# Half of a row sum moved from VectorE to TensorE in the narrow attention heads of an encoder layer

## The chip, the cores and the metric

The kernel runs on one core of a Trainium2 chip. Its engines each follow a program of their own, in order, and meet by semaphores: TensorE (PE: matrix products and transposes into PSUM; PEld is its weight load), VectorE (DVE), ScalarE (ACT), GpSimd (POOL, which here issues the indirect gathers) and SyncE (SP, which issues most other DMAs). The metric is the device time of one execution in microseconds.

## The reference

One encoder layer is applied to a prompt of 256 rows and a sample of 1024 rows, width 1024. Two parts matter here. First the token mixer (16 heads of 64: eight "A" heads with dilated windows, eight "B" heads with a window of 128), an output projection, and a LayerNorm; h is then made for the second part. Second PEER: each row of h picks 16 of 16384 experts in each of 8 heads, so 128 experts, and

```
u   = expert_down[idx]
act = gelu(einsum('thkd,td->thk', u, hc))
wgt = gate * act
out = einsum('thk,thkd->td', wgt, expert_up[idx])
```

So for each row 128 rows of `expert_up` are gathered, each is multiplied by its own weight, and they are summed. All is float32.

## The kernel before

Rows are worked in tiles of 128, one row to a partition: two tiles of prompt, eight of sample. The phases are: modulation, the prompt's projection and attention, the prompt's retrieval (which experts), the sample's projection, the sample's attention, and the experts of the sample's tiles.

The prompt's PEER rows don't get a phase of their own. They are worked *beside* the sample's projection and attention by the class `SideRows`. In the attention each sample tile i takes two chunks of 12 experts: chunk (0, i), for the prompt's first tile p = 0, and chunk (1, i), for p = 1. For each expert k, POOL gathers 128 rows of `expert_down` (`gather_down`, L264) into a ring of 8 slots and of `expert_up` (`gather_up`, L272) into a ring of 4 slots, 512 KB each. VectorE multiplies a down row by h and sums it to one number (`dot_row`, L288), ACT takes the gelu of 12 numbers (`activate`, L278), VectorE multiplies by the gate (`weigh`, L294), and then VectorE adds each up row, times its weight, to the sum of its tile, `sums[p]`, 1024 columns (`add_row`, L303). Each `add_row` raises `upped`, on which POOL's gather of the row four later waits.

The sample's attention (`attention`, seq = 1) loops over eight tiles; the first and the last are written out, the others run in a hardware loop. Each engine's body goes through 16 heads. Heads h = 0 to 7 are the narrow ones (B, 384 keys wide), heads 8 to 15 the wide ones (A, 1024). For a head TensorE makes the scores (`score_pair`, L1057, for two heads at once, issued in the odd head before the pair), VectorE adds the mask and takes the row's minimum (L920), ACT takes the exponential (L840), TensorE transposes the probabilities (L1066), ACT copies them out of PSUM (L798), TensorE multiplies them with the values (`sum_values`, L1081, one head later), and ACT scales the result by the denominator (`finish_head`, L812, two heads later).

The end of tile i-1 is worked inside the heads of tile i. ACT squares the heads' output in head 1 and takes a root (L826). VectorE normalises in head 2 (`merge`, from L935). TensorE turns the merged rows in head 3 (L1087), ACT copies them (L803). TensorE multiplies by `w_out` in two banks (`mix`, L1100): bank 0 in heads 4 and 5, bank 1 in heads 6 and 7, four of eight matmuls in each head. VectorE reads bank 0 in head 6 and bank 1 in head 8 (`read_mix`, L954), and continues with residual and LayerNorm in heads 8 and 9. POOL makes h2 in head 12, TensorE turns it in head 14.

PSUM is used to the last bank: two score tiles of 1024 columns (two banks each), `turn` (two banks) and two `out` banks. Bank 0 of the mix is the right half of `score[1]`, bank 1 the right half of `turn`; narrow heads need only 384 columns of a score tile. Before scores (8,9), which are wide, TensorE waits (`mix_read`) until bank 0 is read.

In VectorE's body the order within a head is: mask of h; in head 8 the read of bank 1; denominator of h-1; the dots of this head; in head 2 the merge; weigh (heads 0 and 8); the up rows of this head; in head 6 the read of bank 0. Twelve rows over eight heads are spread by `rows_of`: 1, 2, 1, 2, 1, 2, 1, 2. Narrow heads add chunk (1, i-1), wide ones chunk (0, i). The last chunk is added behind the loop.

Of the kernel before, what the change touches and what calls it, by code (L numbers as in the profile page):

```python
# [20 lines left out]
P = 128  # L21
D = 1024
# [18 lines left out]
ALU = mybir.AluOpType  # L41
# [50 lines left out]
def modulation(nc, io, keep):  # L92
# [3 lines left out]
    with ExitStack() as ctx:  # L96
# [30 lines left out]
        @block.sync  # L127
        def _(sp):
            sp.dma_start(keep["ident"][:], io["ident"]).then_inc(keep["ident_loaded"], 16)
            sp.dma_start(c_t[:], io["c_t"]).then_inc(small_in, 16)  # L130
            sp.dma_start(bias[:], io["b_mod"].partition_broadcast(2)).then_inc(small_in, 16)
            for b in range(BUFS):
                sp.dma_start(wm[b][:], w_mod[:, :, b * CH:(b + 1) * CH]).then_inc(w_in_sem[b], 16)
            with sp.Fori(1, NCH // BUFS) as r:
                for b in range(BUFS):

                    sp.wait_ge(row_done, (r - 1) * BUFS + b + 1)
                    hold(sp)
                    sp.dma_start(wm[b][:], w_mod[:, :, bass.ds((r * BUFS + b) * CH, CH)]).then_inc(
                        w_in_sem[b], 16)  # L140
            sp.wait_ge(zeroed, 1)
            for slot in (0, 3, 4, 13):
                sp.dma_start(io["kb"][slot], zeros[:]).then_inc(stored, 16)
                sp.dma_start(io["vb"][slot], zeros[:]).then_inc(stored, 16)

            w_in = io["w_in"].rearrange("(c p) n -> p c n", p=P)
            sp.dma_start(keep["w_in_a"][:, :, 0:VA], w_in[:, :, 0:VA]).then_inc(keep["w_in_first"], 16)
            sp.dma_start(keep["w_in_a"][:, :, VA:], w_in[:, :, VA:2048]).then_inc(keep["w_in_loaded"], 16)
            sp.dma_start(keep["w_in_b"][:], w_in[:, :, 2048:INW]).then_inc(keep["w_in_loaded"], 16)

            sp.wait_ge(mod_ready, 1)
            sp.dma_start(io["mod_rows"], mod[:, 2 * D:6 * D]).then_inc(stored, 16)
            sp.wait_ge(stored, 16 * 9)

        @block.scalar
# [5 lines left out]
        def _(dve):  # L161
# [18 lines left out]
            dve.sem_inc(mod_ready, 1)  # L180
            dve.wait_ge(cols_done, 1)

            chain(nc.vector.tensor_copy(keep["mod_cols"][:], cols[:, 0:4 * DC]))
# [3 lines left out]
        def _(pe):  # L187
            pe.wait_ge(silu_ready, 1)
            with pe.Fori(0, NCH // BUFS) as r:
                for b in range(BUFS):  # L190
                    pe.wait_ge(w_in_sem[b], (r + 1) * 16)
                    pe.wait_ge(row_copied, r * BUFS + b + 1)
                    for c in range(DC):
                        mm = nc.tensor.matmul(rows[b % 2][0:2, :], silu[:, 2 * c:2 * c + 2], wm[b][:, c, :],
                                              start=(c == 0), stop=(c == DC - 1))
                    mm.then_inc(row_done, 1)
# [14 lines left out]
class SideRows:  # L211
# [84 lines left out]

    def add_row(self, dve, p, j, k):
        slot = self.slot(p, k, self.up_ring)
        total = self.keep["sums"][p][:]
        dve.wait_ge(self.up_in[slot], self.landed("up_landed", p, j, k, self.up_ring))  # L300

        dve.wait_ge(self.upped, self.upped_done + self.up_ring + self.row(p, j, k))
        self.nc.vector.scalar_tensor_tensor(out=total, in0=self.up[:, slot, :], scalar=self.wgt[p][:, k:k + 1],  # L303
                                            in1=total, op0=ALU.mult, op1=ALU.add).then_inc(self.upped, 1)
# [260 lines left out]
def attention(nc, io, keep, seq):  # L565
# [12 lines left out]
    PAIRS = SEQS[1][1] // 2  # L578
    CONSTS = 48
    M_AT, TURN_AT, MIX_AT, READ_AT, LN_AT, TAIL_AT, H2_AT = 2, 3, ((4, 5), (6, 7)), (6, 8), 9, 12, 14  # L580
    with ExitStack() as ctx:
# [23 lines left out]
        merged_t = sb("merged_t", [P, DC, P])  # L605
        if side:

            free = keep["w_in_a"][:].rearrange("p c n -> p (c n)").rearrange("p (s d) -> p s d", d=D)
            down, up = free[:, 0:DOWN, :], free[:, DOWN:DOWN + UP, :]
            h2_p = [free[:, DOWN + UP + t, :] for t in range(2)]  # L610
            x_in, heads_raw = free[:, DOWN + UP + 2, :], free[:, DOWN + UP + 3, :]
            earlier = 2 * PAIRS * PROJ_CHUNK
            side_rows = SideRows(nc, keep, sb, ATT_CHUNK, PAIRS * PROJ_CHUNK, (earlier + 4, earlier + 4, 2 * PAIRS),
# [20 lines left out]
        out_ps = [ps(f"out{b}", [P, 512]) for b in range(2)]  # L634

        mix_ps = [score[1][:, 512:1024], turn[:, 4:8, :].rearrange("p k q -> p (k q)")]

# [26 lines left out]
        def rows_of(h):  # L664

            return range(h % 8 * ATT_CHUNK // 8, (h % 8 + 1) * ATT_CHUNK // 8)

        def chunk_before(i, h):
# [74 lines left out]
        def _(pool):  # L743
# [12 lines left out]
            def body(i, first, last):  # L756
                for h in range(HEADS):
# [3 lines left out]
                    for k in rows_of(h):  # L761
                        side_rows.gather_down(pool, io, h // 8, i, k)
                    for k in rows_of(h) if not (first and h < 8) else ():
                        side_rows.gather_up(pool, io, *chunk_before(i, h), k)
# [23 lines left out]
        def _(act):  # L788
# [40 lines left out]
            def body(i, first, last):  # L829
                for h in range(HEADS):  # L830
# [16 lines left out]
                    if not (first and h < 2):  # L847
                        finish_head(*before(i, h, 2))
                    if not first and h == 1:
                        square(i - 1)  # L850
                    if not first and h == READ_AT[1] + 1:
                        root(i - 1)
                    if not first and h == H2_AT + 1:
                        after_h2(i - 1)

            def root(j):
# [29 lines left out]
        def _(dve):  # L886
# [37 lines left out]
            def denominator(i, h):  # L924
# [5 lines left out]
                nc.vector.reciprocal(r_den[:, h:h + 1], den[:, h:h + 1]).then_inc(den_ready, 1)  # L930

            def merge(j):

# [44 lines left out]
            def body(i, first, last):  # L978
                for h in range(HEADS):
# [14 lines left out]
                    if side:  # L994
                        if not (first and h < 8):
                            if h % 8 == 0:
                                side_rows.weigh(dve, chain, *chunk_before(i, h))
                            for k in rows_of(h):
                                side_rows.add_row(dve, *chunk_before(i, h), k)
                    if seq == 0 and first and h >= 8:  # L1000
# [33 lines left out]
        def _(pe):  # L1034
            ident = keep["ident"]
            pe.sem_inc(summed, 2)
            pe.sem_inc(h2_turned, 1)

            def score_pair(i, h):
# [55 lines left out]
            def mix(j, c, lo, hi):  # L1095
# [7 lines left out]
                if hi == DC:  # L1103
                    mm.then_inc(mixed, 1)

            def turn_h2(j, g):
                pe.wait_ge(h2_ready, j + 1)
# [4 lines left out]
            def body(i, first, last):  # L1112
                g0 = i * HEADS
                for h in range(HEADS):
                    if h % 2 and h + 1 < HEADS:
                        if not first and h + 1 == BH:
                            pe.wait_ge(mix_read, i * 2 - 1)
                        score_pair(i, h + 1)
                    elif h % 2 and not last:
# [16 lines left out]
                    if not first and h == H2_AT:  # L1136
                        turn_h2(i - 1, g0 + h + 2)

            score_pair(0, 0)
# [273 lines left out]
def experts(nc, io, keep):  # L1413
# [13 lines left out]
    with ExitStack() as ctx:  # L1427
# [36 lines left out]
        stat_ready, rooted, y_ready, y_stored = sem("stat_ready"), sem("rooted"), sem("y_ready"), sem("y_stored")  # L1464
        w_query_rest = sem("w_query_rest")
        block = ctx.enter_context(nc.Block())
# [218 lines left out]
        def _(pe):  # L1685
# [16 lines left out]
            rt.query(pe, 0, 0, 1)  # L1702
            pe.wait_ge(w_query_rest, 32)
            for m in range(1, AHEAD):
# [121 lines left out]
```

## Time and profile before

| | us |
|---|---|
| median of three runs | 4356.67 |
| their lowest and highest | 4354.19, 4360.95 |
| the profiled execution | 4351.26 |
| its span | 4349.4 |
| mean granted TensorE clock | 0.919 |

The profile is of one execution. Its page gives each engine's busy time; other views cut the span into stretches, list waits by who waited for whom, or print instructions in order of time. Where a group line says "x8" it has joined eight records. A line ending in [a <-b] says that the engine stood idle for a us before it and what released it. PEclk is the granted clock of TensorE, 1.00 being 2.4 GHz.

### The profile page before, as it was taken

Reading aid. Unit: us, or ns where it says so; the run is one execution under the profiler, and the core shown is the slowest. Engines: PE = TensorE matmul, PEld = TensorE weight load, DVE = VectorE, ACT = ScalarE, POOL = GpSimd, SP = SyncE. Lnnn points to the kernel's source line nnn. Section 1 sums busy time; section 2 is a strip of 40 time slices with the busy share of each in tenths; the row PEclk is TensorE's granted clock in tenths of the full one; section 3 lists DMA queues with packets and bytes.
Section 4 is the critical chain, followed back from the end, with each engine's and each line's share of the span. In section 5 each row is a group of like instructions: output and inputs, shape, how many; then the busy total and the mean of one; then the engine's idle time right before and its main releaser. Section 6 shows DMA issues by size and latency. Waiting matters only on the chain. (4 is left out here: it accounts for less than half of the span.)

```text
span 4349.4 us, 36790 instructions
## 1 busy us (share of the span) xinstructions
PE 3414.3 (79%) x10274; PEld 1713.8 (39%) x10274; DVE 3048.0 (70%) x7017; ACT 800.6 (18%) x1604; POOL 2673.5 (61%) x2632
## 2 busy tenths in 40 slices
PE   7866599566667763888888888888888888888877
PEld 1435354344444542333333333343333333333333
DVE  1237677688888867777777777777777777777774
ACT  0232111344444431111011011111111011111100
POOL 0000156566666634777777777777777777777775
PEclk9888799688888876999999999999999999999999
DMA  9320588988877767999999999999999999999998
GB/s 330 119 115 25 196 290 307 341 294 289 283 281 282 290 224 267 416 419 417 418 415 414 415 416 415 415 416 414 415 418 412 411 415 412 412 420 417 410 410 324
DMA packets 436080, 1500.23 MB, mean 345 GB/s; under 512 B 47316, under 2 KB 67796, under 8 KB 433620
## 3 DMA queue, kind: packets, MB, share of 16 engines
q0 software_dynamic: 368640, 1342.34, 78.5%
q1 hardware_dynamic: 51928, 128.60, 7.9%
q10 hardware_dynamic: 15360, 27.53, 1.7%
q8 instruction: 63, 1.03, 0.1%
q14 instruction: 89, 0.73, 0.0%
HBM read 1464.96 MB, written 33.33 MB: 344 GB/s over the span
## 5 line engine op out<-in xcount | busy, mean ns | idle before, releaser
L1696 PE MATMUL e_acc<-e_up,e_diag 128*128 128x512 f32 x4096 | 1950.6, 622 | 331.5 <-DMA e_up<-in_up,e_idx 229.3
L1599 DVE CUSTOM_DVE_ANT_0 e_down<-e_down,e_h_ps 128x1024 f32<-128x1024 f32 x1024 | 1244.0, 1219 | 666.9 <-DMA e_down<-in_down,e_idx 664.9
L1696 PEld LDWEIGHTS e_acc<-e_up,e_diag 128*128 128x128 f32 x4096 | 760.9, 195 | 1481.0 <-issue 814.6
L1526 POOL DMA_INDIRECT e_up<-in_up,e_idx x1024 | 1006.5, 983 | 332.4 <-issue 277.3
L1526 POOL DMA_INDIRECT e_down<-in_down,e_idx x1024 | 988.6, 965 | 354.6 <-issue 240.4
L272 POOL DMA_INDIRECT w_in_a<-in_up,a_idx_up x192 | 215.1, 1120 | 259.8 <-DVE sums L303 207.6
L546 PE MATMUL p_acc<-w_in_a,p_h1t 128*128 128x512 f32 x640 | 282.9, 601 | 44.7 <-DVEq L467 44.7
L1066 PE MATMUL a_turn<-ident_sb,a_prob 128*128 128x128 f32 x784 | 143.3, 322 | 192.7 <-ACT a_prob_t L798 161.0
L1239 ACT ACTIVATE e_gate_e<-e_best,e_neg_b 128x16 f32<-128x16 f32 x64 | 19.7, 307 | 1459.1 <-DVEq L1292 1459.1
L264 POOL DMA_INDIRECT w_in_a<-in_down,a_idx_down x192 | 230.2, 1199 | 75.0 <-issue 52.0
L303 DVE SCALAR_TENSOR_TENSOR sums<-w_in_a,a_wgt,sums 128x1024 f32<-128x1024 f32 x192 | 259.3, 1350 | 12.7 <-DMA w_in_a<-in_up,a_idx_up 4.5
L288 DVE CUSTOM_DVE_ANT_0 w_in_a<-w_in_a 128x1024 f32<-128x1024 f32 x192 | 243.7, 1291 | 12.0 <-DMA w_in_a<-in_down,a_idx_down 5.3
L1204 PE MATMUL e_q_ps<-w_in_a,e_h2t 128*128 128x256 f32 x1024 | 237.4, 386 | 16.4 <-DMA e_iota<-in_iota 16.4
L752 POOL TENSOR_TENSOR a_merged<-a_x,a_rows 128x1024 f32<-128x1024 f32 x10 | 26.2, 2616 | 329.9 <-DVE a_x L975 315.3
L1204 PEld LDWEIGHTS e_q_ps<-w_in_a,e_h2t 128*128 128x128 f32 x1024 | 198.6, 194 | 70.9 <-issue 29.2
L1066 PEld LDWEIGHTS a_turn<-ident_sb,a_prob 128*128 128x128 f32 x784 | 100.1, 162 | 279.5 <-issue 145.0
L546 PEld LDWEIGHTS p_acc<-w_in_a,p_h1t 128*128 128x128 f32 x640 | 121.9, 193 | 191.4 <-issue 191.4
L840 ACT ACTIVATE a_prob<-a_prob,a_neg_m 128x384 f32<-128x384 f32 (+2 forms) x160 | 129.7, 811 | 247.6 <-DVE a_neg_m L920 247.6
L1081 PE MATMUL a_out<-a_v_a,a_prob_t 128*128 128x128 f32 x1088 | 161.7, 310 | 0.9 <-ACT a_prob_t L798 0.9
L1081 PEld LDWEIGHTS a_out<-a_v_a,a_prob_t 128*128 128x128 f32 x1088 | 155.5, 226 | 1.3 <-ACT a_prob_t L798 1.2
L1615 DVE TENSOR_TENSOR e_diag<-ident_sb,e_wgt 128x1024 f32<-128x1024 f32 x128 | 151.5, 1224 | 2.3
L1057 PE MATMUL a_score<-a_k_t,a_q_t 64*128 64x512 f32 (+1 forms) x288 | 86.9, 725 | 48.9 <-DVE a_neg_m L920 47.1
(208 smaller groups left out, 3373.9 us busy)
## 6 DMA issues: line engine op xcount, KB each, us to landing
wm<-in_w_mod SPq DMA_DIRECT2D x12, 2048.0 KB, 9.1
w_in_a<-in_w_in SPq DMA_DIRECT2D x4, 4096.0 KB, 18.9
e_down<-in_down,e_idx POOLq DMA_INDIRECT x1024, 9.7
e_up<-in_up,e_idx POOLq DMA_INDIRECT x1024, 9.7
w_in_a<-in_w_query SPq DMA_DIRECT2D x1, 8192.0 KB, 26.6
p_xt<-in_x_t SPq DMA_DIRECT2D x10, 512.0 KB, 3.3
scratch_qt<-p_qk_t ACTq DMA_DIRECT2D x10, 512.0 KB, 3.0
a_q_t<-scratch_qt SPq DMA_DIRECT2D x20, 256.0 KB, 6.3
```

What stands on the lines that cost most here:

```text
L264: pool.indirect_dma_start(self.down[:, slot, :], None, io["down"], bass.IndirectOffsetOnAxis(ap=self.idx_down[p][:, k:k + 1], axis=0)).the ...
L272: pool.indirect_dma_start(self.up[:, slot, :], None, io["up"], bass.IndirectOffsetOnAxis(ap=self.idx_up[p][:, k:k + 1], axis=0)).then_inc( ...
L288: self.nc.vector.tensor_tensor_reduce(self.down[:, slot, :], self.down[:, slot, :], self.h2[p], 1.0, 0.0, ALU.mult, ALU.add, self.dots[p][ ...
L303: self.nc.vector.scalar_tensor_tensor(out=total, in0=self.up[:, slot, :], scalar=self.wgt[p][:, k:k + 1], in1=total, op0=ALU.mult, op1=ALU ...
L546: mm = nc.tensor.matmul(acc[c][:, 0:w], h1t[b][:, k, :], rhs, start=(k == 0), stop=(k == DC - 1))
L1066: mm = nc.tensor.transpose(turn[:, k, :], prob[h % 2][:, k * P:(k + 1) * P], ident[:])
L1081: mm = nc.tensor.matmul(out_ps[h % 2][:, 0:P], prob_t[h % 2][:, k, :], v, start=(k == 0), stop=(k == n - 1))
L1204: mm = nc.tensor.matmul(self.q_ps[:, 0:self.QW], self.h2t[:, k, :], w_query[:, k, bass.ds(e * self.QW, self.QW)], start=(k == 0), stop=(k ...
L1526: pool.indirect_dma_start(ring, None, table, bass.IndirectOffsetOnAxis(ap=index, axis=0)).then_inc(landed, 16)
L1599: nc.vector.tensor_tensor_reduce(row, row, h2_ps[:], 1.0, 0.0, ALU.mult, ALU.add, dots[n % 2][:, s:s + 1]).then_inc(dotted, 1)
L1615: nc.vector.tensor_tensor(diag[n % 2][:, at, :], ident[:].unsqueeze(1).to_broadcast([P, TOPK // 2, P]), wgt[:, at].unsqueeze(2).to_broadca ...
L1696: mm = nc.tensor.matmul(acc[t % 2][:, c * 512:(c + 1) * 512], diag[n % 2][:, s, :], up[:, r % RING, c * 512:(c + 1) * 512], start=n % PH = ...
```

## The change

In the narrow heads, for chunk (1, i-1), each up row is split at column 512. VectorE adds only the right 512 columns. For the left 512, ACT makes a diagonal matrix of the row's 128 weights (the identity, scaled by partition), and TensorE multiplies it with the gathered row and accumulates 12 such products in `half_ps`, the right half of `score[0]`. In head 6 VectorE adds this bank to the left half of `sums[1]`.

Around it: the 12 rows are spread over the narrow heads as 2, 2, 2, 2, 2, 1, 1, 0 (`ups_of`), for POOL, VectorE and TensorE; ACT makes two diagonals in each of heads 0 to 5, in six buffers; POOL's gather also waits until TensorE is done with the slot (`half_added`), from row 4 of the chunk on and for the first four rows of the wide heads' chunk; TensorE's scores (8,9) also wait until VectorE has read `half_ps` (`half_read`). TensorE does the half rows of a head at that head's end. The wide heads' rows and the chunk behind the loop stay on VectorE whole. Elsewhere four semaphores are cleared and one is reused by another name, so that four new ones are free.

```diff
-    def add_row(self, dve, p, j, k):
+    def add_row(self, dve, p, j, k, cols=slice(0, D)):
         slot = self.slot(p, k, self.up_ring)
-        total = self.keep["sums"][p][:]
+        total = self.keep["sums"][p][:, cols]
...
-        self.nc.vector.scalar_tensor_tensor(out=total, in0=self.up[:, slot, :], scalar=self.wgt[p][:, k:k + 1],
+        self.nc.vector.scalar_tensor_tensor(out=total, in0=self.up[:, slot, cols], scalar=self.wgt[p][:, k:k + 1],
                                             in1=total, op0=ALU.mult, op1=ALU.add).then_inc(self.upped, 1)
...
+        half_ps = score[0][:, 512:1024]
...
+        def ups_of(h):
+
+            if h >= 8:
+                return rows_of(h)
+            per_head = (2, 2, 2, 2, 2, 1, 1, 0)
+            at = sum(per_head[:h])
+            return range(at, at + per_head[h])
+
+        def half_row(i, k):
+
+            return (i - 1) * ATT_CHUNK + k
+
+        def half_row_ahead(i, h, k):
+
+            if h < 8:
+                return half_row(i, k - UP) if k >= UP else None
+            return half_row(i, ATT_CHUNK + k - UP) if k < UP else None
...
-                    for k in rows_of(h) if not (first and h < 8) else ():
+                    for k in ups_of(h) if not (first and h < 8) else ():
+                        half = half_row_ahead(i, h, k)
+                        if half is not None and not first:
+                            pool.wait_ge(half_added, half + DIAGS + 1)
+                            hold(pool)
                         side_rows.gather_up(pool, io, *chunk_before(i, h), k)
...
+                    if side and not first and AT_DIAG <= h < AT_DIAG + 6:
+                        for k in range((h - AT_DIAG) * 2, (h - AT_DIAG) * 2 + 2):
+                            diagonal(i, k)
                     if not first and h == 1:
                         square(i - 1)
...
+            def diagonal(i, k):
+
+                act.wait_ge(weighed, i)
+                act.wait_ge(half_added, half_row(i, k) + 1)
+                nc.scalar.activation(diag[k % DIAGS][:], keep["ident"][:], ACT.Copy,
+                                     scale=side_rows.wgt[1][:, k:k + 1]).then_inc(diag_ready, 1)
...
+            def add_half(i):
+
+                dve.wait_ge(half_added, half_row(i + 1, 0) + DIAGS)
+                total = keep["sums"][1][:, 0:HALF_D]
+                chain.then(nc.vector.tensor_tensor(total, total, half_ps, ALU.add))
+                dve.sem_inc(half_read, 1)
...
-                            for k in rows_of(h):
-                                side_rows.add_row(dve, *chunk_before(i, h), k)
+                            if h == 0:
+                                dve.sem_inc(weighed, 1)
+                            for k in ups_of(h):
+                                side_rows.add_row(dve, *chunk_before(i, h), k,
+                                                  slice(HALF_D if h < 8 else 0, D))
+                            if h == HALF_AT:
+                                add_half(i)
...
+            def half_up(i, k):
+
+                slot = side_rows.slot(1, k, UP)
+                pe.wait_ge(diag_ready, half_row(i, k) + 1)
+                pe.wait_ge(side_rows.up_in[slot], side_rows.landed("up_landed", 1, i - 1, k, UP))
+                nc.tensor.matmul(half_ps, diag[k % DIAGS][:], up[:, slot, 0:HALF_D],
+                                 start=(k == 0), stop=(k == ATT_CHUNK - 1)).then_inc(half_added, 1)
...
                         if not first and h + 1 == BH:
                             pe.wait_ge(mix_read, i * 2 - 1)
+                            if side:
+                                pe.wait_ge(half_read, i)
                         score_pair(i, h + 1)
...
                     if not first and h == H2_AT:
                         turn_h2(i - 1, g0 + h + 2)
+                    if side and not first and h < 8:
+                        for k in ups_of(h):
+                            half_up(i, k)
```

## Rows read from the trace of the kernel before

**Rows 1.** The page, section 1: busy time, share of the span, instructions.

```profile
PE 3414.3 (79%) x10274; PEld 1713.8 (39%) x10274; DVE 3048.0 (70%) x7017; ACT 800.6 (18%) x1604; POOL 2673.5 (61%) x2632
```

**Rows 2.** Table by stage (columns in its first line): the attention's tiles 1 to 7.

```profile
core 0: us, PE busy (x) PEld busy (x) DVE busy (x) ACT busy (x) POOL busy (x), PEclk, DMA share, GB/s
905.00:1637.50 732.50, 492.98 (x2476) 344.58 (x2474) 601.12 (x1034) 321.96 (x612) 424.03 (x360) 0.83 0.76 272
```

**Rows 3.** The same table within tile 3, cut at heads 4, 6, 8 and 9.

```profile
1069.17:1094.50 25.33, 14.01 (x78) 11.53 (x78) 19.59 (x43) 15.12 (x32) 16.88 (x15) 0.80 0.98 376
1094.50:1106.90 12.40, 9.33 (x31) 5.67 (x32) 8.73 (x18) 4.05 (x11) 9.73 (x9) 0.72 0.83 271
1106.90:1118.07 11.17, 11.17 (x46) 5.79 (x46) 9.42 (x19) 5.72 (x13) 3.86 (x4) 1.00 0.87 330
1118.07:1129.07 11.00, 5.96 (x30) 3.53 (x28) 7.45 (x15) 1.82 (x4) 5.81 (x6) 0.91 0.80 258
1129.07:1171.47 42.40, 28.99 (x180) 22.27 (x180) 42.05 (x63) 20.73 (x33) 27.88 (x23) 0.86 0.67 222
```

**Rows 4.** VectorE's waits, 925 to 1640: total us, times, longest.

```profile
DVE a_prob L920 <- PE a_score L1057: 24.3, 12, 3.7
DVE a_merged L954 <- PE a_turn L1100: 23.3, 7, 5.1
DVE a_sq L935 <- ACT a_sq L826: 12.6, 6, 2.4
```

**Rows 5.** VectorE's timeline in heads 6 to 8 (start us, us, instruction, idle before).

```profile
1106.91 0.62 DVE L920 CUSTOM_DVE_ANT_0 a_prob<-a_score,a_mask_b,a_neg_sink 128x384 f32<-128x384 f32 x1 [3.58 <-PE a_score L1057]
...
1111.40 0.69 DVE L954 TENSOR_TENSOR a_merged<-a_score,a_rows 128x512 f32<-128x512 f32 x1 [1.26 <-PE a_score L1100]
1112.46 0.62 DVE L920 CUSTOM_DVE_ANT_0 a_prob<-a_score,a_mask_b,a_neg_sink 128x384 f32<-128x384 f32 x1 [0.37 <-DVE a_merged L954]
...
1115.55 2.60 DVE L303 SCALAR_TENSOR_TENSOR sums<-w_in_a,a_wgt,sums 128x1024 f32<-128x1024 f32 x2
...
1122.33 0.69 DVE L954 TENSOR_TENSOR a_merged<-a_turn,a_rows 128x512 f32<-128x512 f32 x1 [3.04 <-PE a_turn L1100]
```

**Rows 6.** TensorE's timeline in heads 3 to 8.

```profile
1096.47 1.97 PE L1087 MATMUL a_turn<-ident_sb,a_merged 128*128 128x128 f32 x8 [3.08 <-ACT a_prob_t L798]
1099.54 0.90 PE L1066 MATMUL a_turn<-ident_sb,a_prob 128*128 128x128 f32 x3 [1.10 <-ACT a_merged_t L803]
1100.23 1.48 PE L1081 MATMUL a_out<-a_v_b,a_prob_t 128*128 128x128 f32 x6
1101.52 4.41 PE L1100 MATMUL a_score<-w_out_sb,a_merged_t 128*128 128x512 f32 x8
...
1112.19 3.60 PE L1100 MATMUL a_turn<-w_out_sb,a_merged_t 128*128 128x512 f32 x8
1115.72 1.99 PE L1057 MATMUL a_score<-a_k_t,a_q_t 64*128 64x512 f32 x8
...
1118.69 3.60 PE L1100 MATMUL a_turn<-w_out_sb,a_merged_t 128*128 128x512 f32 x8
1123.32 1.06 PE L1066 MATMUL a_turn<-ident_sb,a_prob 128*128 128x128 f32 x8 [1.03 <-DVEq L956]
```

**Rows 7.** The mix's first bank over the whole run: ns min/median/max, first and last start.

```profile
L1100 PE MATMUL a_score<-w_out_sb,a_merged_t x160: 592/592/1192, 242.1 to 1619.0; 128*128 128x512 f32 x160
```

**Rows 8.** ACT's scaled copies of a head's output, in the same view.

```profile
L812 ACT ACTIVATE a_heads_out<-a_out,a_r_den x160: 309/314/321, 195.2 to 1587.2; 128x64 f32<-128x64 f32 x160
```

**Rows 9.** VectorE's timeline at the merge of head 2.

```profile
1085.19 0.17 DVE L935 TENSOR_SCALAR a_sq<-a_sq 128x2 f32<-128x2 f32 x1 [2.06 <-ACT a_sq L826]
```

**Rows 10.** The table by stretches again: two with a low clock.

```profile
1075.00:1081.00 6.00, 4.50 (x24) 3.87 (x25) 5.62 (x11) 3.65 (x10) 3.39 (x3) 0.72 1.03 421
...
1096.40:1102.00 5.60, 4.43 (x18) 3.88 (x19) 5.57 (x12) 2.68 (x8) 4.39 (x4) 0.50 0.82 273
```

**Rows 11.** The up gathers between 1069 and 1125: time from issue to landing.

```profile
DMA to landing us min/median/max: 4.6/6.2/9.9
```

More of the change, by code:

```diff
@@ L141, in _ @@
             sp.wait_ge(zeroed, 1)
+            sp.sem_clear(zeroed)
             for slot in (0, 3, 4, 13):
@@ L153, in _ @@
             sp.wait_ge(stored, 16 * 9)
+            sp.sem_clear(stored)
         @block.scalar
@@ L181, in _ @@
             dve.wait_ge(cols_done, 1)
+            dve.sem_clear(cols_done)
+            dve.sem_clear(exped)
             chain(nc.vector.tensor_copy(keep["mod_cols"][:], cols[:, 0:4 * DC]))
@@ L188, in _ @@
             pe.wait_ge(silu_ready, 1)
+            pe.sem_clear(silu_ready)
             with pe.Fori(0, NCH // BUFS) as r:
@@ L579, in attention @@
     CONSTS = 48
+    DIAGS = 6
+    AT_DIAG = 0
+    HALF_D = D // 2
+    HALF_AT = 6
     M_AT, TURN_AT, MIX_AT, READ_AT, LN_AT, TAIL_AT, H2_AT = 2, 3, ((4, 5), (6, 7)), (6, 8), 9, 12, 14
@@ L606, in attention @@
         if side:
+            weighed, diag_ready = sem("weighed"), sem("diag_ready")
+            half_added, half_read = sem("half_added"), sem("half_read")
             free = keep["w_in_a"][:].rearrange("p c n -> p (c n)").rearrange("p (s d) -> p s d", d=D)
@@ L611, in attention @@
             x_in, heads_raw = free[:, DOWN + UP + 2, :], free[:, DOWN + UP + 3, :]
+            diag = [sb(f"diag{b}", [P, P]) for b in range(DIAGS)]
             earlier = 2 * PAIRS * PROJ_CHUNK
@@ L1037, in _ @@
             pe.sem_inc(h2_turned, 1)
+            if side:
+                pe.sem_inc(half_added, DIAGS)
             def score_pair(i, h):
@@ L1117, in body @@
                             pe.wait_ge(mix_read, i * 2 - 1)
+                            if side:
+                                pe.wait_ge(half_read, i)
                         score_pair(i, h + 1)
@@ L1464, in experts @@
         stat_ready, rooted, y_ready, y_stored = sem("stat_ready"), sem("rooted"), sem("y_ready"), sem("y_stored")
-        w_query_rest = sem("w_query_rest")
+        w_query_rest = keep["ident_loaded"]
         block = ctx.enter_context(nc.Block())
@@ L1702, in _ @@
             rt.query(pe, 0, 0, 1)
-            pe.wait_ge(w_query_rest, 32)
+            pe.wait_ge(w_query_rest, 16 + 32)
             for m in range(1, AHEAD):
```

## The prediction

> **What bounds the kernel now.** I read the page first. VectorE is busy 70% of the span and TensorE 79%, so neither bounds it throughout [rows 1]. The table by stage comes next: the seven tiles of the sample's attention that the change touches lie between 905 and 1637.5, 732.5 us, and the experts behind them are not edited. In that stretch VectorE is busy 601 us and TensorE 493 [rows 2]: VectorE leads, but not by much.
>
> The third table cuts one such tile (i = 3, 102.3 us, from 1069.17 to 1171.47) at the heads [rows 3]. Its first four rows are the narrow heads and the mix, the fifth the wide heads from 9 on. There VectorE is busy 42.05 of 42.40 us: only less VectorE work shortens them, and the change takes none there. In heads 0 to 3 it is busy 19.6 of 25.3 us, in heads 4 and 5 8.7 of 12.4, in heads 6 and 7 9.4 of 11.2, in head 8 7.5 of 11.0. TensorE is busy 11.17 of 11.17 in heads 6 and 7. The waits of VectorE over the stage name who is late [rows 4]: TensorE with scores (24.3 us) and with the second mix (23.3), ACT with the square roots (12.6). So in the narrow heads, the only place of the edit, TensorE and a chain through ACT hold VectorE, not the reverse. In VectorE's timeline [rows 5] the mask of head 6 waits 3.58 us for its scores and the second mix read 3.04 us for the mix. In TensorE's [rows 6] everything from the turn of the merged rows at 1096.47 to the second mix's end near 1122.3 follows itself but for 1.10 us: for 26 us TensorE is the bound.
>
> **What the change takes off VectorE.** 12 rows a tile go from 1024 columns to 512. Two full ones take 2.60 us [rows 5], 1.30 each. No half row stands in the trace; the nearest of 512 columns, with an operand in PSUM, is the mix read at 0.69 us [rows 5]. A row saves 0.6 us, 12 save 7.2. The added read of the bank is of the mix read's kind: 1.06 us from its start to the next instruction, its own wait included (1111.40 to 1112.46) [rows 5]. Net 6.1 us a tile, 43 for seven.
>
> **What it adds to TensorE.** A row becomes one matmul of 128x128 by 128x512. The mix has this shape: 8 matmuls a tile and bank, ten tiles, and 160 records [rows 7], so a matmul has two records; four matmuls, "x8", take 3.60 us at full clock [rows 6], 0.90 us each. Whoever takes the 592 ns of one record for a matmul gets a third too little. 12 rows cost 10.8 us a tile: 1.8 in each of heads 0 to 4, 0.9 each in 5 and 6.
>
> **What it adds to ACT.** 12 diagonals of 128 columns. The nearest row is the scaled copy of 64 columns, 314 ns [rows 8]; I take 0.3 us each, since neighbours on ACT overlap a little, bounds 0.2 and 0.45: 3.6 us a tile. Four stand before the square of head 1, on whose root VectorE already waits 2.06 us [rows 9]: two of these fall into ACT's wait for TensorE's values, the other two (0.6 us) are on the path. The rest lies in ACT's waits for masks.
>
> **Heads 0 to 5, step by step.** In heads 0 to 3 VectorE does 8 half rows (5.2 us) where it did 6 full ones (7.8). Of the 2.6 saved, 1.3 lies after the merge, which itself is 0.6 late, so head 4's mask is some 0.6 us earlier, unless the pair of scores (4,5) holds it, which now stands behind half rows 4 and 5 (1.8 us, at half clock 3.6). From the turn of the merged rows on TensorE does four half rows (6 to 9). Rows 6 and 7 lie beside ACT's copy of the turned rows, where TensorE waits 1.10 us now [rows 6]: 0.7 remains, plus 1.8 for rows 8 and 9: +2.5. Against it stands the clock. The granted clock is 0.50, the 1.2 GHz level, from 1096.4 to 1102 [rows 10], after TensorE had stood for 3.08 us [rows 6]. Eight transposes took 1.97 us there against 1.06 at 1123.32, and four mix matmuls 4.41 against 3.60 [rows 6]. With half rows in heads 2 and 3 TensorE stands less, and up to 2.8 us of that can come back: 0.9 on the turn, 0.8 on the mix, and by the ratio 1.06 to 1.97 about 0.4 on head 4's turn and 0.7 on its values. Together -0.6 + 2.5 - (0 to 2.8), so -0.9 to +1.9. I take +0.9, which gives the clock a third.
>
> **Heads 6 to 8: the new wait.** VectorE's read of the bank in head 6 waits for half row 11, which TensorE makes at the end of its own head 6, behind that head's probabilities, values and the first half of the second mix. Now the mix read starts at 1111.40 and the mask of head 7 at 1112.46, while TensorE works on that half mix to 1115.7 (1112.19 + 3.60, less overlap). Behind the new wait VectorE has queued the first mix read, the mask of head 7 and all that follows. TensorE's head 7 begins with scores (8,9), which wait for that mask, for the first mix read and for the bank read. So the engines, side by side before, now take turns: TensorE ends half row 11 at 1115.7 + 1.8 (rows 10 and 11) = 1117.5; VectorE needs 1.06 (bank), 1.06 (mix read), 0.62 (mask) and about 0.1 of signals, 2.85 in all; the pair (8,9) starts at 1120.35 where it was 1115.72: **+4.6 us**. From there to the second mix read it is 6.61 us as before (1115.72 to 1122.33) with TensorE as bound. The two full rows that head 7 loses (2.6 us) only make VectorE's wait there longer. Behind the second mix read VectorE has the same work as before, so the delay stays.
>
> Sum: 0.9 + 4.6 = 5.5 us. On top come two unknowns: the stand of 2.85 us before scores (8,9) may halve the clock, as the one of 3.08 did and the one of 1.03 before 1123.32 did not (0 to 3 us), and the ring (0 to 1). I take 0.5 for both: **6.0 us a tile, 42 us in all**; bounds of a tile 3.7 and 10.
>
> **Gathers.** POOL's gather of row k+4 now waits for TensorE's half row k too, and the down gathers of the next head are queued behind it. Issue to landing takes 6.2 us (4.6 to 9.9) [rows 11]. Rows 8 and 9 wait for half rows 4 and 5, near 1093, so they land near 1100 and hold VectorE some 3 us in head 4. Their cover is the 3.58 us that VectorE waits anyway before head 6's mask; without it they would cost those 3 us. The DMA share in heads 0 to 3 is 0.98 [rows 3]: two more rows there can only land later, never earlier. The last chunk's rows, behind the loop, stay whole. Semaphores cleared and reused elsewhere are a few instructions outside loops: I count nothing, since no wait gets another partner.
>
> The profiled execution took 4351.26 us, span 4349.4; with the sum 4393. It lies 5.4 us under the median of the three runs, 4356.67, and the forecast is a median: 4356.7 + 42 = **4399 us**.
>
> **Rivals.** *VectorE is the bound and TensorE has room* (15%). For it: 601 busy us against 493. If all of the 6.1 us counted: 4356.7 - 43 = 4314; if the new wait ate half, 4335. It decides if half row 11 is done when VectorE comes to the bank; VectorE comes at 1110.1 now (1111.40 less its wait of 1.26) [rows 5], and TensorE's half mix ends 5.6 us after that, which is why I give it little.
> *The clock stays up through the narrow heads* (15%). Half rows among the transposes carry TensorE over its stands. The stretch 1075 to 1081 has 0.72 [rows 10]: full clock would save 6.0 x 0.28 = 1.7 us there, and 1.9 of the 2.8 above are left: 6.0 - 3.6 = 2.4, times 7: 4374 us. Against it: these stands come from ACT's chain, which the change lengthens.
> The Trainium skill, "TensorE: Matmul & The Clock Gate", Part 4: PE-mode transpose, says that transposes don't count as activity the way matmuls do. By it half rows would lift the clock where only transposes ran, so it backs this rival; the eight transposes at 1123.32, at the warm duration behind a mix, neither show nor refute it.
> *Ring and clock both bite* (10%). Half rows 4 and 5 at half clock hold scores (4,5), and the stand in head 7 cools TensorE for 3 us: 10 us a tile, 4427.
> *The forecast* (60%): own range 4382 to 4418.
>
> **Range and chances.** 4352 to 4426 leaves out most of the first rival and half of the third: 2 in 10. A measurement here tells about 0.2%, 8.7 us, from no change. Faster: the first rival but its edge, 0.12. Same: that edge, 0.03, and a third of the second, 0.05. Slower: 0.80.
>
> **What would show it.** Right: a wait of the bank read for TensorE of 6 us or more in each tile; TensorE idle near 2.8 us before scores (8,9); the second mix read 4 to 7 us later, counted from the mask of head 6; tiles of 107 to 110 us; the wide heads still 42.4; VectorE busy 40 us less, TensorE 75 more. Wrong: a tile under 102 us, or a bank read that waits under 2 us; a half row far from 0.90 us; over 2 us a tile of TensorE waiting for rows to land, which would give the ring what I give the new wait; a change in the experts' 2711 us.

## The result, and the profile after

The changed kernel takes 4404.06 us (median of four runs, 4402.29 to 4404.57) against 4356.7. It is slower by 47 us; 4399 was forecast. The ratio is 1.0112, 95% interval 1.0099 to 1.0125. Ratios and intervals here and below are estimated over all runs, so they can differ by 0.1% from the quotient of two medians. The profiled execution took 4402.29 us, its span is 4400.5.

The page, section 1, beside [rows 1]:

```profile
span 4400.5 us, 37644 instructions
PE 3477.0 (79%) x10442; PEld 1734.4 (39%) x10442; DVE 3012.7 (68%) x7024; ACT 824.2 (19%) x1688; POOL 2657.8 (60%) x2632
```

VectorE lost 35 us of work and TensorE gained 63. The experts behind the attention take nearly what they took: 2714.0 us from 1686 on, against 2711.5. So the loss lies in the seven tiles. Tile 3, to be held against [rows 3], looks so (first the stretch and its length, then busy times; the cuts are here: weigh of head 0, mask of head 4, of 6, of 7, second mix read):

```profile
core 0: us, PE busy (x) PEld busy (x) DVE busy (x) ACT busy (x) POOL busy (x), PEclk, DMA share, GB/s
1086.48:1108.70 22.22, 14.27 (x66) 9.27 (x66) 16.32 (x40) 15.00 (x37) 10.18 (x11) 0.92 0.86 311
1108.70:1122.17 13.47, 11.51 (x39) 6.37 (x40) 7.40 (x18) 5.12 (x15) 8.35 (x8) 0.87 0.83 279
1122.17:1134.79 12.62, 10.60 (x38) 5.42 (x36) 4.03 (x9) 1.47 (x5) 6.96 (x8) 1.00 1.00 382
1134.79:1142.27 7.48, 6.57 (x25) 3.17 (x25) 4.28 (x11) 6.07 (x12) 2.47 (x2) 1.00 0.81 289
```

Between masks 6 and 7 VectorE works 4.03 of 12.62 us. The table below puts tile 3 of several kernels side by side, in us after VectorE's weigh of head 0 (L294 before, L299 after), as the start times in the timeline of VectorE give them (before: 1073.41 is zero).

| kernel | mask 4 | mask 6 | mask 7 | second mix read | next weigh |
|---|---|---|---|---|---|
| before | 21.09 | 33.50 | 39.05 | 48.92 | 102.31 |
| after | 22.22 | 35.69 | 48.31 | 55.79 | 108.71 |
| VectorE's part alone | 19.34 | 30.46 | 36.00 | 45.88 | 99.37 |
| TensorE's part alone | 21.35 | 34.95 | 40.50 | 52.09 | 105.81 |
| no read of the bank | 22.58 | 36.10 | 41.64 | 53.23 | 108.40 |
| half rows ahead of the mix | 22.36 | 35.95 | 45.13 | 53.08 | 106.71 |
| before, four dots moved | 21.10 | 33.50 | 39.04 | 48.91 | 98.84 |

Up to mask 6 the tiles of some runs differ by a microsecond and more, so here are means over tiles 2 to 6, read in the same way. "Tile" is the time from one weigh of head 0 to the next.

| kernel | up to mask 6 | mask 6 to second mix read | tile |
|---|---|---|---|
| before | 33.7 | 15.4 | 102.2 |
| after | 35.9 | 20.1 | 109.3 |
| VectorE's part alone | 31.0 | 15.4 | 100.7 |
| TensorE's part alone | 34.5 | 17.1 | 105.6 |
| read in head 7 | 36.7 | 18.4 | 108.4 |
| half rows ahead of the mix | 36.8 | 17.1 | 107.3 |
| no read of the bank | 36.6 | 17.1 | 108.1 |
| no ring | 33.8 | 21.3 | 108.8 |
| no diagonals | 35.7 | 20.1 | 109.2 |
| before, four dots moved | 33.6 | 15.4 | 98.9 |

After against before: 2.2 us are lost up to mask 6, 4.7 from there to the second mix read, and next to nothing in the wide heads (53.4 and 52.9 us here, 53.0 and 53.3 in the mean). The spans differ by 51.1 us. Tile 1 gives 5.5 of them, tiles 2 to 6 give 7.1 each, and tile 7 gives 9.8 up to its second mix read. Tile 7 loses more, 1.5 us of it since its stand before scores (8,9) halved TensorE's clock:

```profile
1574.53 3.67 PE L1116 MATMUL a_score<-a_k_t,a_q_t 64*128 64x512 f32 x8 [2.71 <-issue]
```

The same four matmuls take 1.99 us in tiles 1 to 6 and in every tile of before.

VectorE's timeline around head 6, beside [rows 5]:

```profile
1119.76 0.75 DVE L308 SCALAR_TENSOR_TENSOR sums<-w_in_a,a_wgt,sums 128x512 f32<-128x512 f32 x1 [1.92 <-DMA w_in_a<-in_up,a_idx_up]
1122.17 0.62 DVE L965 CUSTOM_DVE_ANT_0 a_prob<-a_score,a_mask_b,a_neg_sink 128x384 f32<-128x384 f32 x1 [1.67 <-PE a_score L1116]
...
1132.81 0.69 DVE L981 TENSOR_TENSOR sums<-sums,a_score 128x512 f32<-128x512 f32 x1 [7.94 <-PE a_score L1170]
1133.73 0.69 DVE L1006 TENSOR_TENSOR a_merged<-a_score,a_rows 128x512 f32<-128x512 f32 x1 [0.24 <-DVE sums L981]
1134.79 0.62 DVE L965 CUSTOM_DVE_ANT_0 a_prob<-a_score,a_mask_b,a_neg_sink 128x384 f32<-128x384 f32 x1 [0.37 <-DVE a_merged L1006]
...
1142.27 0.69 DVE L1006 TENSOR_TENSOR a_merged<-a_turn,a_rows 128x512 f32<-128x512 f32 x1 [3.16 <-PE a_turn L1159]
```

The bank read (L981) waits 7.94 us for the last half row, and the first mix read and mask 7 come right behind it. TensorE's timeline of the same time, beside [rows 6]:

```profile
1110.66 1.97 PE L1146 MATMUL a_turn<-ident_sb,a_merged 128*128 128x128 f32 x8 [3.78 <-ACT a_prob_t L833]
1112.42 2.62 PE L1170 MATMUL a_score<-w_in_a,a_diag 128*128 128x512 f32 x4
...
1119.31 1.88 PE L1170 MATMUL a_score<-w_in_a,a_diag 128*128 128x512 f32 x4
...
1128.31 3.60 PE L1159 MATMUL a_turn<-w_out_sb,a_merged_t 128*128 128x512 f32 x8
1131.75 1.02 PE L1170 MATMUL a_score<-w_in_a,a_diag 128*128 128x512 f32 x2
1135.66 1.99 PE L1116 MATMUL a_score<-a_k_t,a_q_t 64*128 64x512 f32 x8 [2.89 <-DVE a_neg_m L965]
```

Half row 11 ends at 1132.77, and then TensorE stands 2.89 us until mask 7. The engines take turns at the place and with the length that the prediction gave.

The ring shows in POOL's timeline. This is its gather of row 4 of the chunk, which before waited for VectorE alone:

```profile
1095.26 0.94 POOL L277 DMA_INDIRECT w_in_a<-in_up,a_idx_up  x1 [9.14 <-PE a_score L1170]
```

Over the attention POOL's up gathers wait 23 times, 95.9 us in all, for a half row of TensorE.

### The profile page after: what moved, and what is told of

The parts are those of the page before. It is cut to its first block and busy times, and to the rows that moved or that the text cites. A ratio compares the mean times of both kernels' runs of the same rounds, so it can differ in the third digit from the quotient of the medians.

```text
span 4400.5 us, 37644 instructions
## 1 busy us (share of the span) xinstructions
PE 3477.0 (79%) x10442; PEld 1734.4 (39%) x10442; DVE 3012.7 (68%) x7024; ACT 824.2 (19%) x1688; POOL 2657.8 (60%) x2632
## 5 line engine op out<-in xcount | busy, mean ns | idle before, releaser
L269 POOL DMA_INDIRECT w_in_a<-in_down,a_idx_down x192 | 211.2, 1100 | 74.3 <-issue 49.4
L308 DVE SCALAR_TENSOR_TENSOR sums<-w_in_a,a_wgt,sums 128x1024 f32<-128x1024 f32 (+1 forms) x192 | 210.3, 1095 | 61.7 <-DMA w_in_a<-in_up,a_idx_up 52.1
```

What stands on the lines that cost most here:

```text
L269: pool.indirect_dma_start(self.down[:, slot, :], None, io["down"], bass.IndirectOffsetOnAxis(ap=self.idx_down[p][:, k:k + 1], axis=0)).the ...
```

## The experiments

All against the kernel before on the same chip; ratios with 95% intervals. Diffs are against the changed kernel unless said, and "..." marks lines left out.

**1. The read in head 7.**

```diff
-    HALF_AT = 6
+    HALF_AT = 7
```

> The read of the bank moves from head 6 to the end of head 7. My theory: VectorE's wait of 7.94 us in head 6 costs only what stands behind it before scores (8,9), TensorE's stand of 2.89 us. With the read alone left between half row 11 and the scores (about 1.0 us), the scores start 1.9 us earlier in each of seven tiles: 4391 us. Rival, the wait itself is the cost (7.94 us a tile, or the 4.7 us by which heads 6 to 8 grew): it would hardly change if the read waits at another place, or go down by 4.7 us a tile if the place is all: 4404 or 4371.

4395.08 us, ratio 1.0087 (1.0070 to 1.0104). TensorE's stand before scores (8,9):

```profile
1132.21 1.99 PE L1116 MATMUL a_score<-a_k_t,a_q_t 64*128 64x512 f32 x8 [1.25 <-DVEq L982]
```

1.25 us stand where 2.89 stood: 1.6 x 7 = 11 us, and 9 came back. The rivals said 0 and 33. From mask 6 to the second mix read the tiles are 1.7 us shorter, though mask 6 itself comes 0.8 later. So what counts is not how long VectorE waits, but what lies between half row 11 and the scores.

**2. Half rows ahead of the mix.** The loop over `half_up` moves up in TensorE's body:

```diff
+                    if side and not first and h < 8:
+                        for k in ups_of(h):
+                            half_up(i, k)
                     for c in range(2):
                         if not first and h in MIX_AT[c]:
```

> TensorE does the half rows of a head ahead of its half of a mix, not behind it, so half row 11 ends 3.4 us earlier and the read, the mix read and the mask of head 7 lie beside the mix. Theory: the stand of 2.89 us before scores (8,9) goes, the 1.8 us of rows 10 and 11 stay: 4404 - 7 x 2.9 = 4384 us. If VectorE rather waits for rows to land (the ring), nothing changes much: 4400 or more, since TensorE then waits for rows 8 to 11 itself.

4383.94 us, ratio 1.0063 (1.0045 to 1.0080): as expected. TensorE's timeline in heads 6 and 7:

```profile
1121.73 1.02 PE L1170 MATMUL a_score<-w_in_a,a_diag 128*128 128x512 f32 x2
1122.59 3.60 PE L1159 MATMUL a_turn<-w_out_sb,a_merged_t 128*128 128x512 f32 x8
1126.12 1.99 PE L1116 MATMUL a_score<-a_k_t,a_q_t 64*128 64x512 f32 x8
```

The scores follow the mix without a stand: the chain bank read, mix read, mask 7 now lies beside the mix. A reordering of one engine's work gives back 20 of the 47 us. That this is 7 x 2.9 is partly luck. Tiles 2 to 6 gain 3.0 us behind mask 6 but lose 0.9 before it, 2.0 in all; tile 7 gains 5.9 up to its second mix read, 4.5 of them behind mask 6, where the stand that halved its clock is gone.

**3. No read at all.** `add_half` and the wait for `half_read` are left out.

> VectorE's read of the bank and TensorE's wait for it are left out (the left half of the prompt's second tile is missing from the result); half rows, diagonals and gathers stay. Theory: the stand before scores (8,9) goes, 2.9 us a tile: 4384 us. What then remains over before, 27 us, is TensorE's own work (3.9 us a tile). Rival, the wait of 7.94 us is the whole loss: 4357 us.

4385.88 us, ratio 1.0060 (1.0041 to 1.0078). It ties with experiment 2, whose read stands beside the mix. The added wait with all that it does is worth some 20 us (18 by the medians, 23 by the ratios), and the 7.94 us that the view of waits shows are not what it costs. From mask 6 to the second mix read the tile takes 17.1 us here, in experiment 2 and with TensorE's part alone: 1.7 above before for the two half rows, 3.0 below after for the wait. The whole tile gains only 1.2 us in this trace; mask 6 comes 0.7 later and the wide heads take 1.1 longer, for which no run shows the cause.

**4. TensorE's part alone.**

```diff
-                pe.wait_ge(diag_ready, half_row(i, k) + 1)
-                pe.wait_ge(side_rows.up_in[slot], side_rows.landed("up_landed", 1, i - 1, k, UP))
-                nc.tensor.matmul(half_ps, diag[k % DIAGS][:], up[:, slot, 0:HALF_D],
+                nc.tensor.matmul(half_ps, ident[:], keep["w_out"][:, 0, 0:HALF_D],
...
-                                                  slice(HALF_D if h < 8 else 0, D))
-                            if h == HALF_AT:
-                                add_half(i)
+                                                  slice(0, D))
```

> Only what the change puts on TensorE: VectorE adds whole rows, spread as before, POOL waits as before, no diagonals and no bank read; TensorE makes the twelve matmuls of 128x128 by 128x512 at the same places, from fixed data (identity and a block of w_out), and nobody reads the result. Theory: 1.8 us for rows 10 and 11 and 0 to 1.9 us for rows 4 to 9 are on the path, with a little of the clock given back: 3 us a tile, 4378 us. Rival, TensorE has room: 4357 us. Rival, all 10.8 us of the rows are on the path: 4432 us.

4378.54 us, ratio 1.0050 (1.0033 to 1.0067): 3.1 us a tile, as the theory had it. Of 10.8 us of work 3.1 are on the path: 1.4 up to mask 6 and 1.7 behind it (table above).

**5. VectorE's part alone.** VectorE adds the right 512 columns of the `up` rows, spread by `rows_of`; the diagonals, half rows, bank read and POOL's wait are left out.

> Only what the change takes off VectorE: the narrow heads' rows are added over the right 512 columns, spread over the heads as in the kernel before; no diagonals, no half rows on TensorE, no bank read, no wait of POOL for TensorE (the left half is left out of the result). Theory: only what lies between the merge and the mask of head 4 is on the path, three rows of 0.55 us, 1.7 us a tile: 4345 us. Rival, VectorE is the bound in the narrow heads: 12 x 0.55 = 6.6 us a tile, 4311 us.

4344.25 us against 4358.84, ratio 0.9959 (0.9943 to 0.9974): 15 us by the medians, 18 by the ratio (11 to 25 by its interval), 12 between the spans. The expectation had 12, the rival 46. The table shows mask 4 1.75 us earlier, as worked out; in tile 3, 1.3 us more come between mask 4 and mask 6. There the turn of the merged rows runs at the full clock:

```profile
1090.55 1.10 PE L1136 MATMUL a_turn<-ident_sb,a_merged 128*128 128x128 f32 x8 [1.39 <-ACT a_prob_t L828]
```

1.10 us where [rows 6] has 1.97; TensorE stood only 1.39 us before it. In tiles 5 and 6 it stood 2.04 us, the turn took 1.68, and between masks 4 and 6 nothing was gained (12.5 us, as before). Of the 2.8 us by which mask 6 is earlier in the mean, 1.5 are left at the tile's end: the wide heads take 1.2 us longer, and why is not shown. Even if the half rows cost nothing, the idea could win 12 to 18 us here, not the 43 us of work that it was to take off VectorE.

**6. Without the ring.** TensorE reads a fixed block, POOL does not wait for it.

```diff
-                        half = half_row_ahead(i, h, k)
-                        if half is not None and not first:
-                            pool.wait_ge(half_added, half + DIAGS + 1)
-                            hold(pool)
...
-                nc.tensor.matmul(half_ps, diag[k % DIAGS][:], up[:, slot, 0:HALF_D],
+                nc.tensor.matmul(half_ps, diag[k % DIAGS][:], keep["w_out"][:, 0, 0:HALF_D],
```

> TensorE multiplies a fixed block of w_out instead of the gathered rows, so it needs no landing and POOL's gathers need not wait for it; the left half of the prompt's second tile is left out of the result. All other work is the same. Theory: VectorE's 6.4 us of landing waits a tile are mostly covered by waits for TensorE and ACT, 0.5 to 1 us a tile is on the path: 4399 us. Rival, the ring of four is what holds the narrow heads: 3 us a tile or more comes back, 4383 us or less.

4404.27 us, ratio 1.0113 (1.0094 to 1.0132): nothing came back. But the trace shows two effects that cancel. Mask 4 comes 1.5 us and mask 6 2.1 us earlier than after's (mean of tiles 2 to 6, mask 6 at 33.8 against 35.9), so the late rows were on the path, more than I had expected. In three of those tiles, and in tiles 1 and 7, the stand before scores (8,9), 2.89 us as in the changed kernel (2.71 in tile 7), now lowers the clock. In tile 2:

```profile
1028.09 3.78 PE L1112 MATMUL a_score<-a_k_t,a_q_t 64*128 64x512 f32 x8 [2.89 <-DVE a_neg_m L961]
1031.81 0.90 PE L1121 MATMUL a_turn<-ident_sb,a_prob 128*128 128x128 f32 x3
1032.50 1.49 PE L1136 MATMUL a_out<-a_v_b,a_prob_t 128*128 128x128 f32 x6
```

3.78 us against 1.99 (3.40 to 3.78 in the five tiles). From mask 7 to the second mix read the three inner ones take 10.4, 8.9 and 9.1 us, the other two and tiles 1 to 6 of after 7.5. In the same trace, the granted clock of tile 2 (slow) and tile 3, from mask 7 on:

```profile
1027.20:1037.70 10.50, 9.54 (x25) 4.73 (x25) 4.40 (x11) 6.07 (x12) 0.00 (x0) 0.67 0.17 60
...
1137.30:1144.80 7.50, 6.57 (x25) 3.17 (x25) 4.30 (x11) 6.07 (x12) 0.00 (x0) 1.00 0.54 214
```

VectorE's waits for `up` rows to land fall from 48.9 us over the attention to 21.5, not to the 4.5 of before. The rest stands mostly in head 1, 2.6 to 3.0 us in each of tiles 2 to 6, before rows 2 and 3. POOL waits for no half row before it gathers these two, so that part belongs to the new spread of the rows and not to the ring.

**7. Without the diagonals.**

```diff
-                pe.wait_ge(diag_ready, half_row(i, k) + 1)
-                nc.tensor.matmul(half_ps, diag[k % DIAGS][:], up[:, slot, 0:HALF_D],
+                nc.tensor.matmul(half_ps, ident[:], up[:, slot, 0:HALF_D],
```

> The changed kernel without ACT's diagonals and TensorE's wait for them; TensorE multiplies by the identity instead, so the left half of the prompt's second tile is summed without its weights. All else stays. Theory: 0.6 to 0.7 us a tile (two of the twelve, ahead of the square of head 1) is on the path: 4399 us. Rival, ACT's chain is what heads 0 to 5 lose (all of their 2.2 us a tile): 4389 us.

4405.37 us, ratio 1.0119 (1.0102 to 1.0136). Not even the expected 5 us came back: ACT's part costs nothing that can be measured. Mask 4 stands at 22.23 as with them (tile 3). VectorE's wait for ACT's square root was already down to 1.9 us over the seven tiles in the changed kernel, from 12.6 in [rows 4], behind late rows that now hold VectorE first (2.2 us in head 1 of tile 3); its waits for rows to land are 48.4 us without the diagonals and 48.9 with them. What the diagonals would cost without the ring, no run shows.

**8. Only eight rows split.** Rows 0 to 7 in heads 0 to 3, the other four whole, bank read in head 5. Left out below: four diagonal buffers, half rows on TensorE only in heads 0 to 3, and the counts that follow from eight half rows a tile.

```diff
-            per_head = (2, 2, 2, 2, 2, 1, 1, 0)
+            per_head = (2, 2, 2, 2, 1, 1, 1, 1)
...
-                                                  slice(HALF_D if h < 8 else 0, D))
+                                                  slice(HALF_D if h < 4 else 0, D))
...
-    HALF_AT = 6
+    HALF_AT = 5
```

> Only rows 0 to 7 are split, two in each of heads 0 to 3; rows 8 to 11 are whole on VectorE, one in each of heads 4 to 7; the bank is read in head 5, four diagonal buffers. Theory: heads 6 to 8 are as before the change, heads 0 to 5 keep about 1 us a tile of loss: 4364 us. Rival, the loss sits in heads 0 to 3 (ring, ACT): 2 us a tile and more, 4371 us or above.

4362.66 us, ratio 1.0009 (0.9999 to 1.0018): it can't be told from no change. The best form of the idea that I ran gains nothing.

**9. Dots into the waits, no half rows.** Against the kernel before:

```diff
+        def dots_of(h):
+
+            per_head = (1, 2, 1, 2, 1, 4, 1, 4, 0, 1, 1, 1, 1, 2, 1, 1)
+            at = sum(per_head[:h])
+            return [divmod(n, ATT_CHUNK) for n in range(at, at + per_head[h])]
...
-                    for k in rows_of(h):
-                        side_rows.gather_down(pool, io, h // 8, i, k)
+                    for p, k in dots_of(h):
+                        side_rows.gather_down(pool, io, p, i, k)
...
-                        for k in rows_of(h):
-                            side_rows.dot_row(dve, h // 8, i, k)
+                        for p, k in dots_of(h):
+                            side_rows.dot_row(dve, p, i, k)
```

> The kernel before, with four of the wide heads' dots (the next chunk's) moved into the narrow ones: two more in head 5, where VectorE waits 3.58 us for scores, two more in head 7, ahead of a wait of 3.04 us. The gathers of the down rows follow the same order. Theory: VectorE's work in the wide heads is the path there, work put into its waits in the narrow heads is free: 4 x 1.15 = 4.6 us a tile, over seven or eight tiles 4322 us. Rival, the transfers hold it (DMA share 0.83 to 0.98 in the narrow heads): 4350 us or no gain.

4328.94 us, ratio 0.9933 (0.9916 to 0.9949): faster than both kernels, with the same work on every engine. In the table its tile keeps before's times up to the second mix read and is 3.5 us shorter behind it. In the mean a tile is 3.3 us shorter, of 4.6 us of dots moved out of the wide heads, and 30 us of the expected 37 came. The waits of VectorE over the stage, beside [rows 4]:

```profile
DVE a_prob L926 <- PE a_score L1063: 16.0, 18, 1.8
DVE a_sq L941 <- ACT a_sq L832: 12.2, 6, 2.5
...
DVE a_merged L960 <- PE a_turn L1106: 4.1, 6, 0.8
```

The second mix went from 23.3 to 4.1 us and the scores from 24.3 to 16.0. Part of what did not come back is a new wait of VectorE for the first scores of the next tile, 0.7 to 1.4 us, where before had none:

```profile
1163.30 0.62 DVE L926 CUSTOM_DVE_ANT_0 a_prob<-a_score,a_mask_b,a_neg_sink 128x384 f32<-128x384 f32 x1 [1.37 <-PE a_score L1063]
```

**10. Six dots.** `per_head = (1, 2, 2, 2, 1, 4, 2, 4, 0, 0, 1, 1, 1, 1, 1, 1)`.

> The kernel before with six of the wide heads' dots in the narrow ones, two more than the kernel with four: one in head 2, ahead of VectorE's wait for ACT's root (2.06 us), one in head 6, ahead of its wait for the first mix (1.26 us). Theory: these are free too, 2 x 1.15 = 2.3 us a tile more: 4313 us. Rival, the transfers (DMA share over 0.9 in the narrow heads) or the ring of eight hold it: no better than 4329 us.

4319.15 us, ratio 0.9918 (0.9901 to 0.9934): 10 us better by the medians, 7 by the ratios; 16 were expected. Two of five tiles are about a microsecond longer (97.9 and 97.6 against 96.6). They lose it between masks 4 and 6, where tile 3 has a granted clock of 0.62 and tile 4, one of the shorter ones, 0.72; what lowered it is not shown.

**11. The same on the changed kernel.** Experiment 2 and `per_head = (1, 2, 1, 2, 1, 3, 4, 2, 0, 1, 1, 1, 1, 2, 1, 1)`.

> The changed kernel with half rows ahead of the mixes, and four dots moved from the wide heads into the narrow ones: one more in head 5, three more in head 6, where VectorE waits for the bank. Theory: 20 us from the half rows' place and 4.6 us a tile from the dots: 4352 us. Rival, rows that land late hold the narrow heads: 4375 us.

4369.55 us, ratio 1.0030 (1.0019 to 1.0040): 14 us of the 32 expected. The wait for the bank is filled, but in tiles 5 and 6 TensorE now waits for row 11 (2.75 and 1.96 us). Tile 5:

```profile
1328.39 2.05 PE L1176 MATMUL a_score<-w_in_a,a_diag 128*128 128x512 f32 x2 [2.75 <-DMA w_in_a<-in_up,a_idx_up]
```

The gather of row 11 is queued on POOL behind the three more down gathers of head 6, and a slot is now free only when TensorE is done with it. No run takes these two causes apart. The traces agree that the narrow heads of the changed kernel have little slack for transfers.

## Why the prediction was right, point by point

**The bound.** Right. VectorE's work alone was worth 12 to 18 us of 43 (experiment 5), and experiment 9 shows the reverse: four dots put into its waits moved none of the times up to the second mix read. One reading of [rows 2] was off: 905 to 1637.5 is not tiles 1 to 7. Tile 1 begins at 869, tile 7 ends near 1580, and the rest is work behind the loop; the bound was read from tile 3 and does not hang on it.

**VectorE's saving.** The size was off. A half row takes 0.75 us, not 0.69 or less, and saves about 0.5 us; the page shows 35 us less, not 43. The bank read was as taken, 0.69 us and 0.92 to the next instruction.

The half rows of VectorE in the changed kernel from 905 on, 73 of the 84:

```profile
L308 DVE SCALAR_TENSOR_TENSOR sums<-w_in_a,a_wgt,sums 128x512 f32<-128x512 f32 x73 | 54.8, 751 | 49.4 <-DMA w_in_a<-in_up,a_idx_up 44.8 <-DVE a_wgt L299 1.9 <-DVE a_merged L991 1.8
```

**TensorE's half rows.** Right: two records each, "x4" 1.88 us, so 0.9 a row. Experiment 4 measured 3.1 us a tile, 1.4 up to mask 6 and 1.7 behind it; the terms of the sum are 1.5 (2.5 less a third of the clock's 2.8) and 1.8. The page's busy time grew by 63 us where 75 was forecast; other groups took less at the higher granted clock (0.89 against 0.83 over the stage).

**The new wait.** Right in place, mechanism and size: 4.6 us forecast between mask 6 and the second mix read, 4.7 measured; a stand of 2.85 us forecast, 2.89 measured. The 4.7 are 1.7 for half rows 10 and 11 and 3.0 for the wait, and three traces agree on it (17.1 us in experiments 2, 3 and 4). Experiments 1 to 3 show that it is this chain: shortened to 1.25 us it gives 9 us, laid beside the mix or left out 18 to 20.

**Heads 0 to 5.** 0.9 us forecast, 2.2 measured: this part was too small, and the 0.5 for unknowns did not fill it. The weak step is the cover of the gathers. The prediction had them hold VectorE in head 4 only, under cover of the wait before mask 6, and gave the ring 0 to 1 us. They hold it in heads 1 to 5 (44.8 us of landing waits in the row above), and mask 4 is late by 1.1 us instead of early by 0.6. Experiment 6 gives the sizes: without the ring mask 4 is 0.4 us earlier than before's, near the 0.6 worked out, and mask 6 stands where before's does. So the ring was worth 2.1 us, twice its upper bound, and the rest of heads 0 to 5 nothing where 0.9 was put. These two errors have opposite signs; that the total came out within about a microsecond a tile is partly luck. Experiment 6 also drops TensorE's own wait for landed rows, but the trace of the changed kernel shows no such wait, so what it measures is POOL's wait.

**ACT.** The price was a little low: a pair takes 0.68 to 0.69 us, 0.34 each where 0.3 was put, and a single one 394 ns. Its place on the path was wrong: 0.6 us forecast, nothing measured (experiment 7). The Trainium skill, "ScalarE: Activation LUTs", section "What ACT_TABLE_LOAD costs", gives about 280 ns + 0.833 ns a column for such an instruction with one pointer operand, and an overlap of about 93 ns for neighbours. By it an estimate would be 387 ns for a single one of 128 columns and 0.68 us for a pair; this trace agrees with both.

```profile
L898 ACT ACTIVATE a_diag<-ident_sb,a_wgt x84: 388/394/401, 872.4 to 1555.7; 128x128 f32<-128x128 f32 x84
```

**The clock.** The first mix and the values behind the turn came back to full speed (the second row of the stage table has 0.87 where [rows 3] has 0.72), the turn itself did not: 1.97 us after a stand of 3.78. The stand of 2.89 us did not lower the clock in tiles 1 to 6 of the changed kernel, but the one of 2.71 us did in tile 7, and in experiment 6 it did in five of seven tiles. The prediction left this open at 0 to 3 us and took 0.5 for it and the ring together; that it stayed near 0 in most tiles was luck.

**The rivals.** VectorE as the bound: refuted by experiment 5. Clock up throughout: half true, and too little. Ring and clock together: the ring was there, the cooling only in tile 7; experiment 6 had it in five tiles, with the ring gone.

The forecast is 5 us low. Heads 0 to 5 cost 1.3 us a tile more than their term, of which the 0.5 for unknowns took a part; the new wait is within 0.1 us of what it measured. By the ratios VectorE's part alone gives -18 us and TensorE's +22; together with bank read, ring and diagonals they give +49. The parts do not add. The upper bound of a tile was also summed short: its terms (1.9, 4.6, 3 and 1) make 10.5 and not 10.

**The signs.** The bank read waits 54.4 us in seven tiles, 7.8 each, where 6 or more was named; the tile's mean of 109.3 lies in 107 to 110; TensorE waits for no row to land. Of the signs of being wrong none came.

## What to carry to other kernels

Read the wait of the engine that you mean to relieve: work taken off an engine that is waiting anyway is worth little, and the same wait is where work from a stretch that it does bound can be put. Here four such operations a tile gave 30 us. When another engine makes a result that the first one waits for, let it make the result before its long group of own work and not behind it, so that both work side by side (20 us here). Price a new wait by the stand it makes on the engine that others wait for (2.9 us), not by its own length (7.9 us). When a buffer gets a second reader, price the slot that comes free later: this ring of four cost 2.1 us a tile.

## What the hardware showed that I had not expected

The same stand before the same four wide matmuls left the clock at its full level or halved it. 2.89 us left it up in tiles 1 to 6 of the changed kernel (1.99 us for the four), 2.71 us lowered it in tile 7 (3.67), and in experiment 6 stands of 2.71 and 2.89 us lowered it in five tiles of seven (3.40 to 3.78). From mask 7 to the second mix read that costs 1.4 to 3 us. What decides which of the two it is, no run here shows.

Halving the columns of VectorE's multiply-and-add takes it from 1.28 to 0.75 us, 59%, not half: about 0.2 us of it does not shrink.
